# Eight extra dense matmuls ahead of each direction's key transposes, in heads 1 to 3 of a bidirectional HGRN2 trunk layer

**Trace summary.** How to read it: one execution, slowest core, us unless ns; L and a number is a source line. 1 busy time by engine, 2 the same in 40 slices (tenths; PEclk the granted TensorE clock), 3 DMA queues, 4 the chain that set the end, 5 groups by cost and what they waited for, 6 DMA issues and landing times.

```text
span 774.1 us, 11795 instructions; the slowest of 8 cores (758.8 to 774.1 us)
## 1 busy us (share of the span) xinstructions
PE 642.9 (83%) x3858; PEld 352.5 (46%) x3920; DVE 279.1 (36%) x478; ACT 252.6 (33%) x416; POOL 110.2 (14%) x185
## 2 busy tenths in 40 slices
PE   0044798968779667979999976999999999999995
PEld 0021344544445434435555443555555555444465
DVE  0005462375756552154344354412221212111434
ACT  0156752372826324302222466311111111112021
POOL 0000210562827143000000000000000000000000
PEclk9999998896959678899999998999999999999998
DMA  8894461530405654398366206454445332000203
GB/s 167 225 192 77 115 119 28 94 78 1 89 1 113 127 128 121 144 211 238 68 110 118 47 0 110 82 102 92 93 92 99 74 66 38 1 1 1 109 25 140
DMA packets 25514, 72.33 MB, mean 93 GB/s; under 512 B 3056, under 2 KB 12016, under 8 KB 21488
## 3 DMA queue, kind: packets, MB, share of 16 engines
q0 software_dynamic: 6912, 44.57, 31.8%
q1 hardware_dynamic: 18544, 27.01, 11.4%
HBM read 108.27 MB, written 7.86 MB: 150 GB/s over the span
## 4 chain that ended last, share of the span: by engine, by line
PE 71%; issue 7%; ACT 6%; DMA 6%; DVE 5%; SPq 3%; POOL 1%; DVEq 0%; ACTq 0%; POOLq 0%
PE ps L477 42%; PE ps L672 12%; PE ps L657 4%; PE ps L648 3%; SPq L1116 3%; DMA ring<-w_mrg 3%; PE ps L527 3%; ACT hT L723 2%; DVE ntmp L883 2%; PE ps L566 2%; PE ps L564 1%; DMA ring<-w_ada 1%; PE ps L491 1%; PE ps L515 1%; DMA pw<-poolw 1%
## 5 line engine op out<-in xcount | busy, mean ns | idle before, releaser
L477 PE MATMUL ps<-hT,ring 128*128 128x512 bf16 (+1 forms) x1784 | 348.3, 354 | 18.5 <-DMA ring<-w_mrg 8.4
L477 PEld LDWEIGHTS ps<-hT,ring 128*128 128x128 bf16 x1824 | 181.5, 100 | 178.5 <-issue 41.3
L1014 DVE TENSOR_TENSOR actT<-ps,silt 128x512 bf16<-128x512 f32 (+1 forms) x66 | 39.7, 603 | 146.8 <-PE ps L477 138.6
L841 ACT ACTIVATE silt<-ps 128x512 f32<-128x512 f32 (+1 forms) x66 | 34.6, 525 | 143.4 <-PE ps L477 142.9
L672 PE MATMUL ps<-actT,fow 128*128 128x512 bf16 (+1 forms) x390 | 71.7, 343 | 0.3
L1007 DVE SCALAR_TENSOR_TENSOR xT<-ps,modT,xT 128x512 f32<-128x512 f32 (+1 forms) x48 | 31.3, 661 | 94.7 <-PE ps L672 72.9
L707 ACT ACTIVATE sqb<-xT 128x512 bf16<-128x512 f32 (+1 forms) x48 | 25.8, 555 | 107.6 <-DVE xT L1007 73.9
L672 PEld LDWEIGHTS ps<-actT,fow 128*128 128x128 bf16 x396 | 38.7, 98 | 32.9
L491 PE MATMUL ps<-scT,ring 128*128 128x2 bf16 x384 | 11.9, 165 | 43.9 <-ACT scT L682 38.2
L657 PE MATMUL ps<-mergedT,ring 128*128 128x512 bf16 (+1 forms) x190 | 38.4, 364 | 0.2
L527 PE MATMUL ps<-ring,hT 128*128 128x512 bf16 x157 | 36.5, 390 | 1.1 <-issue 0.6
(11 more groups left out here) (118 smaller groups left out, 638.3 us busy)
## 6 DMA issues: line engine op xcount, KB each, us to landing
ring<-w_ada POOLq DMA_DIRECT2D x12, 1024.0 KB, 10.4
ring<-wffin POOLq DMA_DIRECT2D x11, 1024.0 KB, 8.0
xT<-x SPq DMA_DIRECT2D x8, 1024.0 KB, 18.5
ring<-w_mrg POOLq DMA_DIRECT2D x8, 768.0 KB, 8.7
fow<-wffout POOLq DMA_DIRECT2D x6, 704.0 KB, 10.8
y<-xT SPq DMA_DIRECT2D x8, 512.0 KB, 3.0
ring<-w_head POOLq DMA_DIRECT2D x4, 768.0 KB, 9.2
invb<-invc SPq DMA_DIRECT2D x4, 640.0 KB, 7.8
```

Of the source, the lines that this page charges most:

```text
L477: ins = pe.matmul(pt[:, 0:n], w[:, kc, :], hT[:, kc, t0:t0 + n], start=kc == 0, stop=kc == KC - 1)
L841: act.activation(silt[:, N[it] % 2, 0:n], ps_of(it, 0)[:, 0:n], AF.Silu, bias=0.0, scale=1.0).then_inc(a_ff, 1)
L1014: dve.tensor_tensor(actT[:, j, t0:t0 + n], ps_of(it, 1)[:, 0:n], silt[:, N[it] % 2, 0:n], ALU.mult).then_inc(v_act, 1)
```

**Starting point.**

| what | value |
|---|---|
| time, median of 3 runs (range) | 776.13 us (775.39 to 781.18) |
| time of the profiled execution | 775.65 us |
| its span, slowest core | 774.1 us |
| spans of the 8 cores | 758.8 to 774.1 us |
| mean granted TensorE clock of the 8 cores, as a share of full | 0.935 to 0.940 |
| TensorE matmul busy | 642.9 us (83% of the span) |
| VectorE / ScalarE / GpSimd busy | 279.1 / 252.6 / 110.2 us |
| chain of waits that ended last: TensorE's share | 71% |

**Task.**

```python
def hgrn2_scan(q, k, v, logf, s0):          # chunkwise, per head and direction
    def step(S, inp):
        qt, kt, vt, gt = inp
        b = jnp.cumsum(gt, axis=-2)
        o_inter = jnp.einsum('bhtd,bhde->bhte', qt * jnp.exp(b), S)
        ...
        scores = jnp.einsum('bhtd,bhsd,bhtsd->bhts', qt, kt, decay)
        o_intra = jnp.einsum('bhts,bhse->bhte', scores, vt)
        S_new = jnp.exp(b_last)[..., None] * S + jnp.einsum(
            'bhsd,bhse->bhde', kt * jnp.exp(b_last[:, :, None, :] - b), vt)
        return S_new, o_inter + o_intra

def trunk_layer(x, mod, ...):
    h = rmsnorm(x, norm1_g) * (1.0 + scale1) + shift1
    zq, zf_fwd, zf_bwd, zi, zog, zpool, zga, zgb = jnp.split(h @ w_in, SPLITS, axis=-1)
    o_a, S_f, S_b = hgrn2_branch(zq, zf_fwd, zf_bwd, zi, zog, lb, hgrn_norm_g, s0_fwd, s0_bwd)
    ...                                      # pooling branch o_b
    merged = jax.nn.sigmoid(zga) * (o_a @ w_branch_a) + jax.nn.sigmoid(zgb) * (o_b @ w_branch_b)
    x = x + gate1 * (merged @ w_out)
    h2 = rmsnorm(x, norm2_g) * (1.0 + scale2) + shift2
    g_part, u_part = jnp.split(h2 @ w_ffn_in, 2, axis=-1)
    return x + gate2 * ((jax.nn.silu(g_part) * u_part) @ w_ffn_out), S_f, S_b
```

**Modification.** In heads 1 to 3, part 0 of `tr` now issues eight matmuls for each direction after the wait for its bank and before the wait for the key tile. Each multiplies the constant matrix of ones by 512 columns of `hT` and overwrites the whole bank; no result is read, and the transposes then fill the same bank. Head 0 is left as it was.

```diff
+WARM = 8
...
                     ptb = bank_for(it, 0).bitcast(BF16)
                     pe.wait_ge(v_set, 1)
+                    if part == 0 and hh >= 1:
+                        for q in range(WARM):
+                            pe.matmul(banks[TILES[(it, 0)][0]][:], onesb[:], hT[:, q % KC, 0:512], start=True, stop=True)
                     pe.wait_ge(v_kd, 2 * hh + dr + 1)
                     for i in tiles:
                         o = (i - 8 * part) * 128
```

**Effect.** The kernel now needs 0.75% more time.

| | before | after |
|---|---|---|
| time, median of 9 runs (range) | 776.13 us (774.01 to 781.18) | 782.85 us (780.90 to 784.99) |
| ratio after / before | | 1.0075, 95% interval 1.0055 to 1.0095 |
| span, slowest core | 774.1 us (core 6) | 782.3 us (core 2) |
| matmul busy on that core | 642.9 us | 661.2 us |
| VectorE / ScalarE / GpSimd busy | 279.1 / 252.6 / 110.2 us | 278.7 / 252.8 / 109.4 us |

The kernel became 0.75% slower. Two of the ten executions of one experiment's kernel (direction 0's group alone, 835.73 and 855.76 us) were in a slower state of one die; its ratio leaves them out, and without them its median is 774.25 us instead of 774.77. In the profile after, line 551 is the new group (the eight extra matmuls of one direction), 555 the transposes (551 before), 568 and 570 the scores (564 and 566), 606 the norm matmul, 478 and 528 the projections.

What follows compares the result with a forecast made beforehand. The prediction took TensorE to bound the kernel, with 71% of the chain of waits. It set 10.5 us of filler cost against 11 us returned by the clock, about nothing: 775.5 us, range 766 to 784.

Steps and rivals of the forecast that it cites:

- direction 0's group as hidden in the wait for ScalarE's `rstd`: Direction 0's eight fillers before its transposes: nearly free, since TensorE idled 0.93 us and then 3.58 us there.
- Direction 1's group: Direction 1's eight fillers lie on TensorE's path: 1.8 us a head at full clock, about 3.5 us at half.
- the clock give back 3.5 to 4 us a head: Faster scores, transposes, `u` and first projections after direction 1's fillers return 3.5 to 4 us a head, 11 in sum.
- the 10.5 us of cost: Direction 1's fillers in three heads at half clock: 3 x 3.5 = 10.5 us; at full clock 5.4 us.
- The price of half clock in the scores: Direction 1's scores took 3.6 us at half clock; at full clock half of that was estimated.
- When the clock returns: Direction 1's fillers, 3.5 us of dense work, should mostly bring the clock back before the scores.
- How long it stays: The raised clock was to speed up work through the first projections, part of 3.5 to 4 us a head.
- fillers at half clock that don't bring it back before the projections, 786 us: Clock falls no later, direction 1's fillers don't raise it before projections: 776 + 10 = 786 us; slower by over 1%, 0.14.
- 764 us with the clock held throughout: Clock held throughout: about 6 us a head back for 1.8 us paid, near 764 us; faster by over 1%, 0.21.

**Why the prediction was wrong.**

**Main cause.** The change puts a group of eight dense matmuls of 512 columns on TensorE's path ahead of direction 1's transposes in three heads, and they run at half clock, 3.57 us a group in heads 1 and 2. With that group alone the kernel took 785.36 us, 1.25% more than before (interval 1.02 to 1.49%). With direction 0's group alone it took 774.77 us, 0.28% less (interval 0.08 to 0.47%). Together they took the measured 782.85 us, 0.75% more than 776.13 us (interval 0.55 to 0.95%). That half clock is what makes the group dear shows in a kernel with 14 further matmuls in direction 0's idle time: on two cores the same group then took 1.89 us in head 2, and the head was no longer than before.

**What held.** The prediction took direction 0's group as hidden in the wait for ScalarE's `rstd`. It was: alone it left heads 1 and 2 at 42.29 and 42.59 us, against 42.31 and 42.70 us. Direction 1's group was taken as on the path, and at 3.5 us each for half clock; it measured 3.57 us. The Trainium skill, TensorE: Matmul & The Clock Gate, section "Wait — 56ns, not 53.3ns?", has back-to-back matmuls of N columns start N/1.2 ns apart at half clock and N/2.4 + 2.5 ns apart at full; by that eight of 512 columns take an estimated 3.4 and 1.7 us from the first start to the next instruction's. The trace agrees: from the start of such a group to that of the transposes behind it was 3.36 us at half and 1.72 us at full.

**The step that failed.** The prediction let the clock give back 3.5 to 4 us a head and so cancelled the 10.5 us of cost; it ended at no change, 775.5 us. The cost came: the groups put about 10 us on the path (3.36 us each in heads 1 and 2, 3.2 us in head 3, by starts). The return didn't: the three heads grew by 7.57 us, so about 2.3 us came back, not 11. In heads 1 and 2, which grew by 3.20 and 3.12 us, it was 0.2 us each; direction 1's scores became 0.30 and 0.48 us shorter, and what follows them 0.21 and 0.48 us longer. In head 3, with a growth of 1.25 us, it was nearly 2 us. Direction 0's group has a part in that (alone it shortened head 3 by 1.8 us), but with direction 1's group alone head 3 grew by 1.89 us, so over 1 us came back without it. Three parts of the step were wrong.

1. *The price of half clock in the scores.* The prediction guessed that they would take half of 3.6 us at full clock. They are 64-column matmuls in pairs; a pair follows the one before after 0.36 us at half and 0.27 to 0.28 us at full clock, so ten pairs give back about 0.8 us, not 1.8. Eight dense 512-column matmuls took 3.57 and 1.89 us, so the filler pays nearly double for half clock, and the scores that it was to speed up gain less than a quarter. The profile before had this price, in head 0, which the change leaves as it is. There the granted clock was 1.00 from 118 to 123 us, the ten transposes took 0.72 us and not 1.23, and a pair of scores 0.27 us:

```profile
118.36 0.72 PE L551 MATMUL ps<-identb,kT 128*128 128x128 bf16 x10
120.13 0.19 PE L564 MATMUL ps<-qT,kT 128*128 128x64 bf16 x1 [1.04 <-DVE ktok L929]
...
120.40 0.20 PE L564 MATMUL ps<-qT,kT 128*128 128x64 bf16 x1
```

2. *When the clock returns.* It was to rise before the scores. In head 1 of the profiled core it stayed at 0.50 from 174 to 193 us, past the group, the transposes and the scores. In head 2 it rose about when the group ended, and was at 0.93 from 227 to 231 us.
3. *How long it stays.* In head 2 it was back at 0.50 from 231 to 235 us, in the scores, and the stretch with the next head's first projections took 5.40 us against 5.05 us before; in head 1, 5.81 against 5.75 us. With 16 matmuls instead of eight in direction 1's group, and none in direction 0's, the clock did rise inside the group (5.0 to 6.5 us for 16), and still the projections of the profiled core took 4.7 and 5.9 us instead of the 3.6 us of full clock. That kernel took 788.23 us, and its three heads 3.6 us more than with eight, so warming longer cost more here.

**The rivals.** The prediction named an outcome that came in part: fillers at half clock that don't bring it back before the projections, 786 us. For heads 1 and 2 that is what happened, but for a short return in the scores; the time lies 3 us lower, and head 3, which grew by 1.25 us and not by 3.5, accounts for most of that. This rival fell under slower by over 1%, at 0.14; what came, 0.75% slower, fell under within 1%, at 0.65, though not for the reason given. Its other rival, 764 us with the clock held throughout, was mis-sized in the same term. With 14 further matmuls in direction 0's idle time, two cores kept the full clock through head 2's transposes and scores: the group took 1.89 us there and the head 42.65 us, where before it took 42.70 us in the mean. That gave back some 1.8 us, which only pays for the group. The projections of that head still took 4.85 us, against 3.62 us for sixteen at full clock in the kernel before; with these 1.2 us, an estimate of the return of a clock held throughout is 3 us a head, not 6. No run held it that long.

**What stays open.** Why the clock stayed up longer in head 3 than in heads 1 and 2 is not settled. In head 3 TensorE was idle 1.20 us between direction 0's first eight and last two transposes, in heads 1 and 2 2.98 and 3.11 us. The 14 further matmuls filled that idle time, and the stretch of direction 0's scores fell from 4.07 and 4.01 us to 3.45 and 3.39 us in heads 1 and 2 (means of the cores), so the idle time has a part in it. But on six of the eight cores direction 1's group still took 3.1 to 3.6 us in head 2, and on all eight 3.2 to 3.6 us in head 1. The part behind head 3 differs by up to 10 us between cores, before and after the change; waits for weight transfers make up much of that, and why these come late on some cores was not tried.

**What to carry to other kernels.**

A filler that warms TensorE is worth placing only where the engine is idle for a reason that the filler doesn't delay; the same matmuls behind a wait that the next work shares are paid in full, and at half clock they are paid nearly double. Before counting on a clock's return, read from the trace how long each stage takes at either level; a head or layer that already ran at the other level shows it, as head 0 did here. The 64-column scores gained far less than dense matmuls. And look at what follows the filler: here the clock fell again in the scores, before the dense work that was to profit.

**What the runs showed of the hardware.**

The granted clock fell here in stretches in which TensorE was counted busy for most of the time. With 16 matmuls in direction 1's group and none in direction 0's, the scores of head 1 followed each other without idle time, and four of them in the timeline of TensorE show the fall:

```profile
185.45 0.19 PE L568 MATMUL ps<-qT,kT 128*128 128x64 bf16 x1 [1.35 <-ACT ktok L797]
...
185.72 0.20 PE L568 MATMUL ps<-qT,kT 128*128 128x64 bf16 x1
...
186.28 0.23 PE L568 MATMUL ps<-qT,kT 128*128 128x64 bf16 x1
...
186.64 0.23 PE L568 MATMUL ps<-qT,kT 128*128 128x64 bf16 x1
```

A pair takes 0.27 us at first and 0.36 us from 186.28 us on; the granted clock was 0.73 from 184 to 189 us and 0.50 from 189 to 193 us. A high busy share on the page was thus no sign that the clock would stay.

The same 64-column matmuls lost little to the clock: 0.36 against 0.28 us a pair, where 512-column matmuls in a row went from 1.89 to 3.57 us for eight, and ten 128-column transposes from 0.72 to 1.23 us.
